# Dilated attention in a decoder layer: near groups merged, far position factors multiplied after the exponential

### What does this kernel compute?

```python
DILATED_BRANCHES = ((128, 1), (512, 4), (2048, 16))
# query t attends, in branch (w, d), to keys t - d*j for j = 0..w/d
for offs, bias in branches:
    logits = einsum('bqhd,bqkhd->bhqk', qi, k[:, tq - offs]) * scale + bias
    logits = where(valid, logits, -inf)
    m = max(logits); p = exp(logits - m); den = sum(p); o = p @ v / den
    ...
out = sum(w * o) / sum(w)          # w: den, brought to a common maximum
```

### What does the change do?

Three things. In the near tiles the separate group for the last block is dropped; its scores go into the columns of the first group that the table masked before, and the table has the real values there. In the far tiles the identity matmul with the table is dropped: the far half of the table holds exponentials of the bias (and zeros), and VectorE multiplies the exponentials with it (`mf`) before the value matmuls. For the division, the reciprocal is placed 7 instead of 5 steps after a tile, and the transfer that spreads it is a step of its own at 10.

```diff
@@ units_near
-    for slot, parts in ((3, ((0, 0, 0, 4),)), (2, ((1, 0, 1, 4), (-2, 0, 0, 1))),
+    for slot, parts in ((3, ((0, 0, 0, 3), (3, 0, 3, 4))), (2, ((1, 0, 1, 4), (-2, 0, 0, 1))),
                         (1, ((2, 0, 2, 4), (-1, 0, 0, 2))), (7, ((0, 1, 0, 2), (2, 1, 2, 4))),
-                        (8, ((1, 1, 1, 3), (3, 1, 3, 4), (-1, 1, 0, 1))), (0, ((3, 0, 3, 4),))):
+                        (8, ((1, 1, 1, 3), (3, 1, 3, 4), (-1, 1, 0, 1)))):
@@ order_attention
-            O.later(5, lambda: O.add("rc", d))
+            O.later(7, lambda: O.add("rc", d))
+            O.later(10, lambda: O.add("rb", d))
             O.later(14, lambda: O.add("fm", d, M, h))
...
                 O.add("mb", k, O.nth("mb"), unit)
+            elif kind == "f":
+                O.add("mf", k, O.nth("mf"), load, unit)
@@ pe_p, table: the far columns from the exponentiated bias
-                    e.matmul(ps[b][:, 0:w], lhsT=eb[:, h * 128:(h + 1) * 128], rhs=oh[:, n * 512:n * 512 + w],
-                             start=True, stop=True).then_inc(full[b], 1)
+                    for c0, c1 in ((0, LN), (LN, LU)):
+                        a, z = max(n * 512, c0), min(n * 512 + w, c1)
+                        if a < z:
+                            tab = (eb if c0 == 0 else xb)[:, h * 128:(h + 1) * 128]
+                            mm = e.matmul(ps[b][:, a - n * 512:z - n * 512], lhsT=tab, rhs=oh[0:tab.shape[0], a:z],
+                                          start=True, stop=True)
+                    mm.then_inc(full[b], 1)
@@ pe_a, far scores and far values
-                        for hd in range(2):
-                            e.matmul(r3(pairs[p][:, hd * 512:hd * 512 + 512], 128)[:, :, c0:128], lhsT=ident,
-                                     rhs=P["TF4"][:, half, hd, c0:128].unsqueeze(1).to_broadcast([128, 4, 128 - c0]),
-                                     start=True, stop=False)
...
-                                              rhs=r3(P["Q"], 128)[rows, c0 // 8:16, res], start=False, stop=j == 3)
+                                              rhs=r3(P["Q"], 128)[rows, c0 // 8:16, res], start=True, stop=True)
...
-                        q.wait_ge(e_done, g + 1)
+                        q.wait_ge(mf_done, mask_of[g] + 1)
@@ act_p, dve_p: the exponentiated bias
+                    q.wait_ge(rb_in, 48)
+                    e.activation(out=relx, in_=relx, func=AF.Exp).then_inc(rb_exp, 1)
...
+            e.tensor_copy(out=r3(xb, 128), in_=relx.unsqueeze(2).to_broadcast([32, 8, 128])).then_inc(eb_done, 1)
@@ dve_a
+                if k == "mf":
+                    _, g, m, load, unit = t
+                    q.wait_ge(e_done, g + 1)
+                    q.wait_ge(tn_done, 2 * load + 2)
+                    half, c0 = unit
+                    p0 = pb3[g % 6][:, 0, c0:128]
+                    pv = bass.AP(p0.tensor, p0.offset, [list(p0.ap[0]), [512, 2], [128, 4], [1, 128 - c0]])
+                    t0 = PA[load % 2]["TF4"][:, half, 0, c0:128]
+                    tv = bass.AP(t0.tensor, t0.offset, [list(t0.ap[0]), [128, 2], [0, 4], [1, 128 - c0]])
+                    e.tensor_tensor(out=pv, in0=pv, in1=tv, op=ALU.mult).then_inc(mf_done, 1)
...
-                    e.memset(T[:, 768:896], UNSEEN)
...
+                    e.tensor_copy(out=T[:, 768:896], in_=T[:, 0:128])
@@ sp_a
                     e.dma_start(out=rd_d[d].rearrange("(p c) -> p c", c=8), in_=rcp[d % 2]).then_inc(rd_out, 16)
+                elif k == "rb":
+                    d = t[1]
                     q.wait_ge(rd_out, 16 * (d + 1))
                     q.wait_ge(fm_done, 2 * (d - 1))
                     e.dma_start(out=rbc[d % 2], in_=bass.AP(rd_d.tensor, d * 1024, [[0, 64], [1, 1024]])).then_inc(rb_bc[d % 2], 16)
```

More of the change, by code:

```diff
@@ L513, in build_program @@
             "w_ck", "w_ka", "w_cq", "w_ukv_in", "w_va", "w_uq_in", "w_qa"))
-        rb_in, oh_in, eb_done = sem("rb_in"), sem("oh_in"), sem("eb_done")
+        rb_in, oh_in, rb_exp, eb_done = sem("rb_in"), sem("oh_in"), sem("rb_exp"), sem("eb_done")
         ust_out, tt_dve, tt_act = [sem(f"ust_out{i}") for i in range(2)], sem("tt_dve"), sem("tt_act")
@@ L537, in build_program @@
         tp_done, tn_tmp, tn_done = sem("tp_done"), sem("tn_tmp"), sem("tn_done")
-        s_full, e_done, mb_done, pv_done = sem("s_full"), sem("e_done"), sem("mb_done"), sem("pv_done")
+        s_full, e_done, mb_done, mf_done, pv_done = sem("s_full"), sem("e_done"), sem("mb_done"), sem("mf_done"), sem("pv_done")
         oc_done, den_in, rc_done, rd_out, fm_done = sem("oc_done"), [sem(f"den_in{i}") for i in range(2)], sem("rc_done"), sem("rd_out"), sem("fm_done")
@@ L615, in build_program @@
         relb, eb = st.f32(8, parts=64), st.b16(8 * 128, parts=BIAS_ROWS)
+        xb, relx = st.b16(8 * 128, parts=32), st.f32(8, parts=32)
         ust = [st.b16(LU) for _ in range(2)]
@@ L689, in pe_p @@
                     q.wait_ge(oh_in, 16)
-                    q.wait_ge(eb_done, 3)
+                    q.wait_ge(eb_done, 4)
                     q.wait_ge(free[b], u)
-                    e.matmul(ps[b][:, 0:w], lhsT=eb[:, h * 128:(h + 1) * 128], rhs=oh[:, n * 512:n * 512 + w],
-                             start=True, stop=True).then_inc(full[b], 1)
+                    for c0, c1 in ((0, LN), (LN, LU)):
[5 more added lines that the diff above has]
+                    mm.then_inc(full[b], 1)
                 elif k == "tr":
@@ L848, in pe_a @@
                             q.wait_ge(tp_done, 2 * load + 2)
-                        if kind != "b":
+                        if kind == "n":
                             q.wait_ge(tn_done, 2 * load + 2)
@@ L897, in pe_a @@
                                               lhsT=wide(PA[load % 2]["V"][:, n, hd * 65:(hd + 1) * 65]),
-                                              rhs=pb3[g % 6][:, hd, i0 * 128:i1 * 128], start=first, stop=last)
+                                              rhs=pb3[g % 6][:, hd, i0 * 128:i1 * 128],
+                                              start=first and n == unit[2][0][0],
+                                              stop=last and n == unit[2][-1][0])
                         mm.then_inc(pv_done, 1)
                     elif kind == "f":
-                        q.wait_ge(e_done, g + 1)
+                        q.wait_ge(mf_done, mask_of[g] + 1)
                         for j in range(4):
@@ L1183, in dve_tables @@
             e.tensor_tensor(out=gkn, in0=gcols[:, G_QB:G_QB + 1], in1=gcols[:, G_KB:G_KB + 1], op=ALU.mult).then_inc(tab_done, 1)
-            q.wait_ge(rb_in, 32)
+            q.wait_ge(rb_in, 48)
+            q.wait_ge(rb_exp, 1)
+            e.tensor_copy(out=r3(xb, 128), in_=relx.unsqueeze(2).to_broadcast([32, 8, 128])).then_inc(eb_done, 1)
             e.memset(eb[64:BIAS_ROWS, :], 1.0).then_inc(eb_done, 1)
             e.tensor_copy(out=r3(eb[0:64, :], 128), in_=relb.unsqueeze(2).to_broadcast([64, 8, 128])).then_inc(eb_done, 1)
-            q.wait_ge(eb_done, 2)
+            q.wait_ge(eb_done, 3)
             e.tensor_tensor(out=r3(eb[32:64, :], 128), in0=relb[32:64, :].unsqueeze(2).to_broadcast([32, 8, 128]),
@@ L1298, in dve_a @@
                 k = t[0]
-                if k == "tn":
+                if k == "mf":
[8 more added lines that the diff above has]
+                    e.tensor_tensor(out=pv, in0=pv, in1=tv, op=ALU.mult).then_inc(mf_done, 1)
+                elif k == "tn":
                     _, pair, hd = t
@@ L1636, in sp_p @@
         def sp_p(q, e):
-            for rows in (slice(0, 32), slice(32, 64)):
-                e.dma_start(out=relb[rows, :], in_=relb_d).then_inc(rb_in, 16)
+            for rows in (relb[0:32, :], relb[32:64, :], relx):
+                e.dma_start(out=rows, in_=relb_d).then_inc(rb_in, 16)
             for dst, src in ((pti, postm_d), (invf_row, invf_d), (gcols, gcols_d), (grow, grow_d)):
@@ L1786, in build_program @@
         head_end = {t[3]: t[2] for t in plan_a if t[0] == "PV" and t[1] == "b"}
-        mask_of = {t[1]: t[2] for t in plan_a if t[0] == "mb"}
+        mask_of = {t[1]: t[2] for t in plan_a if t[0] in ("mb", "mf")}
         half_stg = 1 + max(t[-1] for t in plan_p if t[0] == "kb" and t[1] == 3)
@@ L1857, in static_consts @@
     seen = np.flatnonzero(times)
+    near = seen[seen < LN]
     for r in (0, 32):
-        oh[r + bucket[seen], seen] = 1.0 / SCALE_A
+        oh[r + bucket[near], near] = 1.0 / SCALE_A
+    far = seen[seen >= LN]
+    oh[bucket[far], far] = 1.0
     rest = np.where(times > 0, np.log(np.maximum(times, 1.0)) / SCALE_A, UNSEEN)
```

### Where does the old version spend its time?

How to read it: one execution, slowest core, us unless ns; L and a number is a source line. 1 busy time by engine, 2 the same in 40 slices (tenths; PEclk the granted TensorE clock), 3 DMA queues, 4 the chain that set the end, 5 groups by cost and what they waited for, 6 DMA issues and landing times.

```text
span 1434.9 us, 26486 instructions; the slowest of 8 cores (1421.0 to 1434.9 us)
## 1 busy us (share of the span) xinstructions
PE 1247.4 (87%) x8920; PEld 640.2 (45%) x8920; DVE 490.3 (34%) x916; ACT 742.1 (52%) x1357; POOL 244.6 (17%) x294
## 2 busy tenths in 40 slices
PE   2878888888986778889888888898999999999998
PEld 1334444444443544444455555454444444444444
DVE  6535445544552342442111111265311411411320
ACT  3545656656566886666799999633301300310310
POOL 4151151152261201533130000032000000000000
PEclk9999999999999899999999999999999999999999
DMA  9973844736359920333679513189612002002001
GB/s 199 176 109 100 148 92 126 146 75 122 64 101 149 284 59 17 125 123 80 128 127 185 109 44 132 44 253 234 118 44 74 1 30 89 0 30 80 9 30 59
DMA packets 106755, 147.54 MB, mean 103 GB/s; under 512 B 35389, under 2 KB 79421, under 8 KB 105856
## 3 DMA queue, kind: packets, MB, share of 16 engines
q1 hardware_dynamic: 77296, 104.90, 30.6%
q0 software_dynamic: 29328, 40.96, 15.9%
HBM read 126.00 MB, written 45.89 MB: 120 GB/s over the span
## 4 chain that ended last, share of the span: by engine, by line
PE 66%; ACT 16%; issue 7%; DVE 5%; DMA 3%; SPq 1%; ACTq 0%; another core or an unknown queue 0%; POOL 0%; DVEq 0%; POOLq 0%
PE pp L971 15%; PE pp L981 15%; ACT arena L1110 10%; PE pp L883 5%; PE pp L951 4%; PE pp L734 4%; PE pp L720 4%; PE pp L742 3%; PE pp L922 2%; PE pp L856 2%; PE pp L896 2%; PE pp L806 2%; PE pp L861 1%; PE pp L701 1%; ACT arena L1024 1%
## 5 line engine op out<-in xcount | busy, mean ns | idle before, releaser
L1110 ACT ACTIVATE arena<-pp,arena 128x1024 bf16<-128x1024 f32 (+7 forms) x384 | 294.7, 929 | 18.9 <-PE pp L883 11.1
L1136 ACT ACTIVATE arena<-pp 128x512 f32<-128x512 f32 x128 | 76.5, 598 | 314.8 <-PE pp L971 313.1
L883 PE MATMUL pp<-arena 128*128 128x512 bf16 (+3 forms) x640 | 181.9, 354 | 49.1 <-ACT arena L1110 37.0
L971 PE MATMUL pp<-arena 128*128 128x512 bf16 x1024 | 222.9, 380 | 0.0
L981 PE MATMUL pp<-arena 128*128 128x512 bf16 x1024 | 221.7, 379 | 0.0
L971 PEld LDWEIGHTS pp<-arena 128*128 128x128 bf16 x1024 | 100.5, 98 | 121.6 <-issue 1.7
L981 PEld LDWEIGHTS pp<-arena 128*128 128x128 bf16 x1024 | 100.2, 98 | 120.8
L922 PEld LDWEIGHTS pp<-arena 128*128 128x128 bf16 x2176 | 115.8, 100 | 73.1 <-issue 23.4
L922 PE MATMUL pp<-arena 128*128 128x65 bf16 x2176 | 134.0, 197 | 14.9 <-DVE arena L1367 5.7
L1408 DVE TENSOR_TENSOR arena<-arena 128x512 bf16<-128x512 f32 x128 | 88.7, 693 | 136.0 <-ACT arena L1136 136.0
L720 PE MATMUL pp<-arena 128*128 128x512 bf16 x384 | 94.9, 396 | 13.9 <-DVE arena L1240 5.6
(11 more groups left out here) (159 smaller groups left out, 1485.0 us busy)
## 6 DMA issues: line engine op xcount, KB each, us to landing
arena<-xr SPq DMA_DIRECT2D x48, 512.0 KB, 7.9
arena<-w_ff POOLq DMA_DIRECT2D x16, 1024.0 KB, 25.8
h_d<-arena SPq DMA_DIRECT2D x16, 512.0 KB, 9.0
arena<-h_d SPq DMA_DIRECT2D x16, 512.0 KB, 3.6
out<-arena SPq DMA_DIRECT2D x16, 512.0 KB, 2.6
vf_d<-arena SPq DMA_DIRECT2D x128, 32.5 KB, 5.8
va_d<-arena SPq DMA_DIRECT2D x8, 520.0 KB, 10.4
vb_d<-arena SPq DMA_DIRECT2D x8, 520.0 KB, 12.5
```

What stands on the lines that cost most here:

```text
L883: mm = e.matmul(pairs[p][:, lo * 128:hi * 128], lhsT=P["K"][:, n * 128:(n + 1) * 128], rhs=P["Q"][:, lo * 128:hi * 128], start=True, stop= ...
L971: mm = e.matmul(ps[b], lhsT=W13[:, kk, f * 128:(f + 1) * 128], rhs=hnT4[:, c, kk, :], start=(kk == 0), stop=(kk == 7))
L1110: e.activation(out=pf[:, i0 * 128:1024], in_=pairs[p][:, i0 * 128:1024], func=AF.Exp, scale=rkB3[:, n, h:h + 1]).then_inc(e_done, 1)
L1136: e.activation(out=rl[n % 2], in_=ps[b], func=AF.Relu).then_inc(free[b], 1)
```

### How long did it take before?

| what | value |
|---|---|
| median of 3 runs | 1436.16 us (1435.45 to 1438.24) |
| the profiled execution's own time | 1436.58 us |
| its span, slowest core (all: 1421.0 to 1434.9) | 1434.9 us |
| TensorE matmul busy | 1247.4 us (87%) |
| ScalarE busy | 742.1 us (52%) |
| VectorE busy | 490.3 us (34%) |
| GpSimd busy | 244.6 us (17%) |
| chain that ended last | PE 66%, ACT 16%, issue 7%, DVE 5%, DMA 3% |

### What was predicted before the run?

TensorE was taken to set the pace in head group A, with VectorE or ScalarE limiting the changed far tiles; 14 us near plus 5 us far made 19 us saved, so 1417.5 us, range 1409 to 1427.

### Did it help?

Faster: a run takes 0.68% less time than it did.

The kernel got faster, by half of what was forecast. The ratio of the time after to the time before is 0.9932, 95% interval 0.9906 to 0.9957, which is 9.8 us of 1438.75; 19 were forecast. The medians of six runs, 1438.75 and 1431.09 us, lie closer together because two of the six after the change were executions in which one die's clock was lower; the ratio leaves those out. The profiled execution took 1425.66 us, its slowest core spans 1424.0 us (1434.9 before).

A forecast was written before the change was run, and what follows sets the result against it.

The forecast's parts named there:

- the far part: Far tiles of head group A: table matmuls go, VectorE multiplies instead; 5 us saved together.
- Dropping the small near group: Near tiles of head group A: 0.95 us falls away in a tile, sixteen tiles make 15 us, 14 counted.
- The product: VectorE's multiplication of 896 and 384 columns a far tile: estimated 1.6 us a tile, 6.4 a pair, 26 in all.
- VectorE would be full in the second and third pair: Far tiles where next tables are built: VectorE, busy 12.16 of 20 us, gets 6.4 more and limits; 0.5 us saved.
- The division: Later reciprocal and split of the division's transfers: spare VectorE and the DMA queue waits; counted as nothing.
- The additions to the first stage: A small exponential, one copy and eight narrow matmuls in the first stage: off its path, no cost counted.
- The strongest way to the other side: Delayed products hold value matmuls; each pair's far phase grows 4.5 us, 18 against 15 gained, ending at 1439; slower 0.04.

### Why was the prediction wrong?

The direction was right and the size was wrong: 1417.5 us (19 us less) were forecast, and the ratio of 0.9932 makes 9.8 us less. The main cause: the far part (the table matmuls dropped, the products on VectorE in their place), which was to save 5 us, cost some 5. It shortened the far phases (from a pair's first far scores to its first near scores) and lengthened the near phases behind them by more, because TensorE drops there to the lower of its two clock levels. With the near merge and the later division but without the far part, the far phases took 38.3 us, the near phases 101.5, and the last matmul began at 1410.6 us; with the far part they took 32.5 and 108.0, and it began at 1415.8. The clock loss (the length of a stretch times one minus its granted clock) of the four near phases was 0.9 us without and 6.7 with it. The timed ratios are 0.9900 without (interval 0.9864 to 0.9936) and 0.9932 with it (0.9906 to 0.9957); they overlap, so the 5 us rest on the stages.

*Dropping the small near group was to save 14 us.* The size was right for the step alone: with only the near groups merged, the four near phases went from 117.5 to 101.9 us, 15.6 less, at an undisturbed clock. In the whole change they took 108.0, and 9.5 of the 14 arrived. The step that failed is the silent assumption that the near tiles would still run at the clock of the trace before. On the slowest core the kernel before shows clock 1.00 over group A and the changed kernel 0.92; in the second to fourth near phase the clock loss is 5.0 us, the median of the cores, where every kernel without the products has 0.0.

*The far part was to save 5 us.* In the far phases it did, 37.9 to 32.5 us, but partly by luck. The product was sized too dear, 1.6 us a tile from a copy out of PSUM, where it measured 0.614 + 0.355 = 0.97 us; the second and third pair gained 1.2 and 0.8 us where 0.5 was counted, the first 1.2 where 2.2 was. The Trainium skill, in "VectorE: DVE Perf Modes", section "The perf-mode tier table", has `tensor_tensor` on bf16 in SBUF at twice the plain rate and with any operand in PSUM at the plain one. The trace fits that: the product took 614 ns, the copy of as many columns out of PSUM, another operation, 1082.

That VectorE would be full in the second and third pair was right: it was busy 14.66 of 16 us around the third pair's far tiles. The 12.16 of 20 us that this was read from covered more than the far tiles; in the far phase itself VectorE had been busy 7.35 of 9.04 us already before. What was missed is that this costs twice, once in the wait and again in the clock after it. With the tables of the next pairs built outside the far phases, the clock loss in those near phases fell from 5.0 to 0.9 us, which ties the clock to VectorE's queue. The whole change was 0.9903 of the time before with that, no faster than without the far part. The Trainium skill, in "TensorE: Matmul & The Clock Gate", section "HAM oscillation — how this bites in real kernels", tells of matmul groups that wait for transfers and start again throttled. Here the clock fell after shorter waits, for other engines: the same sixteen matmuls took 0.75 us before and 1.25 us after waits of 0.47, 0.50 and 0.96 us. How much of it the waits do is open. Waits of 0.5, 0.3, 1.0 and 0.7 us on the same core, and one of 1.62 us for a product with the tables built elsewhere, left the clock at 1.00. The kernels with the products also lack the table matmuls on TensorE there, and no run separates these two.

*The division was counted as nothing.* It is not nothing, in either direction. With five groups a tile instead of six, fewer steps lie between a tile and its division. With the near merge alone, the stage in which the dense heads resume grew from 217.2 to 225.4 us; with the later division as well it is 220.3, so that change is worth some 5 us and leaves 3 unpaid. In the whole change the last near tile waits on all cores some 8 us for a division behind the weights' issue on GpSimd, and TensorE 6.3 us or more (2.6 to 5.7 before). Issuing the weights later cut the wait to 2.6 us on two cores and left 6 on two others, where the division's own transfers came late. The far products need the later division as well: with the far part alone and the division as before, VectorE waited for denominators ahead of a product, 3.89 us in one place, and the ratio was 1.0127, with its shortest execution 0.3% above the kernel before.

*The additions to the first stage were held to be off its path.* This term, put at nothing, failed too. The dense heads started at 448.2 us instead of 444.6, and every kernel with the far tables starts them at 448 to 450, those without at 444.6 to 446.0. The added bias load does delay the first transposes by 2 us, but moving it back gained nothing. What goes with the delay is the clock: 20.5 to 22.3 us of clock loss up to the dense heads in all five kernels with the far tables, 16.2 to 17.9 in the three without (medians over the cores; single cores reach from 10 to 29). Less this loss, all eight kernels start the dense heads at 426 to 428 us. From 270 to 325 us the five lose 2.0 to 3.4 us of clock, the other three nothing on any core, and TensorE's waits there are the same within 0.3 us on the cores looked at; why the clock differs is open.

*The strongest way to the other side*, products held behind copies so that each far phase grows, was half right. Products were held, but the far phases shrank in every kernel that had them, and the near phases paid. Where the products were held longest, with the old division and the far part alone (3.74 us on the core looked at), a reciprocal that waited for a transfer stood ahead, not a copy.

By stages, medians over the cores: start +3.6, lower dense heads +1.4, far -5.4, near -9.5, upper dense heads +3.3, the rest -1.4, together -8.0 (the last matmul's start itself: -6.2); between the two slowest cores it is -10.9, and the timed ratio says -9.8.

### What carries over to other kernels?

Here work moved from TensorE to VectorE shortened its own stage by 5.8 us and lengthened the next by 6.5, through the clock: after such a move read the granted clock of the stage that follows, not only of the one that was changed. When a tile gets fewer steps, every distance that is counted in steps shrinks with it, so look again at what was placed so many steps later. A product on an engine that works in order is late when something ahead of it waits for a transfer, as the reciprocal did for 3.89 us, so look at what stands before it in the queue.

### What did the runs show of the hardware?

TensorE's granted clock fell to its lower level (1.2 of 2.4 GHz) after waits none of which was long: 0.47, 0.50 and 0.96 us within 3 us on the changed kernel's slowest core. Longer ones did not always do it: on the slowest core of the kernel before, the whole of group A ran at 1.00 with single waits of 1.10 to 1.45 us for VectorE in it, and with the tables of the next pairs built outside the far phases a wait of 1.62 us for a product left it at 1.00. What decides is open.

A load of 32 rows of 32 bytes, issued ahead of the first load of x, moved that load's issue by 0.47 us (4.33 to 4.80) and its arrival, by ScalarE's first wait, from 12.43 to 14.32 us, on the slowest cores of the two traces; with the small load issued behind five loads of x it was 12.98.
